# Weight parts of the GLA and sparse stages made by ScalarE and VectorE instead of GpSimd

## The diff under test

GpSimd's two loops are gone. In the GLA stage ScalarE makes the nine high parts and VectorE the nine low parts, at places between their other work (`split()`), the ninth of each at the end of the stage. In the sparse stage the first six slots are split by ScalarE and VectorE, three of them before the steps and three in steps 0, 1 and 3; in every step VectorE makes the low parts of the step's slots between `factor(s - 1)` and `add_output(s - 2)`. No load and no product moves.

```diff
--- before.py
+++ after.py
@@ -908,12 +908,6 @@
                         load(sp, s)
                     clear(sp, used)
 
-                @block.gpsimd
-                def _(pool):
-                    for s in block_slots("gla", "kv", SPLITS_AHEAD):
-                        high(pool, s)
-                        low(pool, s)
-
                 @block.tensor
                 def _(pe):
                     def keys_turned(t):
@@ -1011,22 +1005,36 @@
                             b = wait_bank(act, SK[half], i)
                             empties(act.copy(sk[:, i, half * HALF:(half + 1) * HALF], b[:, :]), SK[half], i)
 
-                    for t in range(3):
-                        keys_out(t)
+                    parts_ = iter(block_slots("gla", "kv", SPLITS_AHEAD))
+
+                    def split():
+                        s = next(parts_, None)
+                        if s is not None:
+                            high(act, s)
+
+                    keys_out(0)
+                    split()
+                    keys_out(1)
+                    split()
+                    keys_out(2)
                     act.wait_ge(hx_ok, 4)
                     act.activation(hu[:, :], hu[:, :], ACT.Sigmoid, scale=GELU_SCALE).then_inc(hsig, 1)
-                    for t in range(3, 5):
-                        keys_out(t)
+                    keys_out(3)
+                    split()
+                    keys_out(4)
                     act.wait_ge(hid_turned, 1)
                     act.copy(hgT[:, :, :].rearrange("p a n -> p (a n)"), bank[4][:, 0:4 * NCMP]).then_inc(hgt_ok, 1)
-                    for t in range(5, OWN):
-                        keys_out(t)
+                    keys_out(5)
+                    split()
+                    keys_out(6)
                     act.wait_ge(kc_full, 1)
                     act.copy(vcn[:, :], bank[4][0:NCMP, ND:2 * ND])
                     act.copy(kcr[:, :], bank[4][0:NCMP, 0:ND]).then_inc(kcs, 1)
                     logs_and_exps(act)
                     croots.guess(act)
+                    split()
                     product_out(0)
+                    split()
                     act.wait_ge(o_full, 1)
                     act.copy(o[:, :], bank[5][:, :]).then_inc(o_out, 1)
                     act.wait_ge(o_out, 1)
@@ -1036,12 +1044,23 @@
                     oroots.guess(act)
                     act.wait_ge(kct_full, 1)
                     act.copy(kcraw[:, 0:NCMP], bank[4][0:64, 0:NCMP]).then_inc(kct_out, 1)
+                    split()
+                    split()
                     act.wait_ge(o_turned, 1)
                     act.copy(oG[0][:, :, :].rearrange("p h c -> p (h c)"), bank[4][:, :]).then_inc(oh, 1)
                     product_out(1)
+                    for s in parts_:
+                        high(act, s)
 
                 @block.vector
                 def _(dve):
+                    parts_ = iter(block_slots("gla", "kv", SPLITS_AHEAD))
+
+                    def split():
+                        s = next(parts_, None)
+                        if s is not None:
+                            low(dve, s)
+
                     dve.tensor_copy(hx[:, :], bank[7][0:NCMP, :]).then_inc(hx_ok, 1)
                     dve.memset(sTm[:, :, :], 0.0).then_inc(zero_ok, 1)
                     dve.memset(kcraw[:, NCMP:64], 0.0).then_inc(zero_ok, 1)
@@ -1171,6 +1198,11 @@
             highs[FIRST_OWN - 2].append(split_here[1])
             for n, s_ in enumerate(split_here[2:]):
                 highs[FIRST_OWN + n * (N + 2 - FIRST_OWN) // len(split_here[2:])].append(s_)
+            first_splits = list(range(block_end["gla"] + SPLITS_AHEAD["gla"], late))
+            highs[0].insert(0, first_splits[3])
+            highs[1].insert(0, first_splits[4])
+            highs[3].insert(0, first_splits[5])
+            assert len(first_splits) == 6
             cb_table = [at(f"cb_table{i}", x, [P, S]) for i, x in enumerate((X + 16, X + 20, X + 24, X + 53))]
             cb_in = [sem(f"d_cb_in{i}") for i in range(4)]
 
@@ -1204,13 +1236,6 @@
                     load_table(table[h % 2], h, t_in[h % 2])
                     if h % 2:
                         slots_in((0, 3, 7, len(todo))[h // 2])
-
-            @block.gpsimd
-            def _(pool):
-                for s in block_slots("nsa", "gla", SPLITS_AHEAD):
-                    if s < late:
-                        high(pool, s)
-                    low(pool, s)
 
             @block.tensor
             def _(pe):
@@ -1363,9 +1388,12 @@
 
                 act.wait_ge(g_turned, 1)
                 act.copy(grev[:, :], bank[TURN][:, 0:24]).then_inc(g_ok, 1)
+                high(act, first_splits[0])
                 act.wait_ge(ex_in, 16)
                 act.copy(expandb[:, :], expandf[:, :]).then_inc(ex_ok, 1)
                 for n, (br, a, m) in enumerate(KEYS):
+                    if n == 3:
+                        high(act, first_splits[1])
                     act.wait_ge(k_turned, n + 1)
                     b, cols = bank[SCORES[n % 2]], slice(a * P, (a + m) * P)
                     act.copy(kH[br][0:64, cols], b[0:64, 0:m * P]).then_inc(kh, 1)
@@ -1377,6 +1405,7 @@
                     act.wait_ge(q_turned, n + 1)
                     act.copy(qS[0:64, 4 * n:4 * n + 4, :],
                              bank[SCORES[n]][0:64, :].rearrange("p (h c) -> p h c", h=4)).then_inc(q_high, 1)
+                high(act, first_splits[2])
                 for s in range(N + 2):
                     if s == 3:
                         taken(turn_of["pen"])
@@ -1433,6 +1462,7 @@
                     src = bass.AP(full_.tensor, full_.offset + CMP_BLOCK - 1, [list(full_.ap[0]), [CMP_STRIDE, NCMP]])
                     dve.tensor_copy(cbias[:, h, 0:NCMP], src).then_inc(cb_out, 1)
 
+                low(dve, first_splits[0])
                 low_keys(0)
                 nroots.refine(dve)
                 dve.tensor_tensor(nqh, nqh, with_dim(nroots.r, 2, ND), ALU.mult).then_inc(nq_ok, 1)
@@ -1444,11 +1474,13 @@
                     cmp_bias(h)
                 low_keys(2)
                 low_keys(3)
+                low(dve, first_splits[1])
                 for n in range(2):
                     dve.wait_ge(q_high, n + 1)
                     dve.tensor_tensor(qS[64:128, 4 * n:4 * n + 4, :], bank[SCORES[n]][0:64, :].rearrange("p (h c) -> p h c", h=4),
                                       qS[0:64, 4 * n:4 * n + 4, :].bitcast(F32), ALU.subtract).then_inc(q_low, 1)
 
+                low(dve, first_splits[2])
                 for h in range(4, NH):
                     cmp_bias(h)
 
@@ -1534,6 +1566,8 @@
                         choose()
                     if 2 <= s <= N:
                         factor(s - 1)
+                    for s_ in highs[s]:
+                        low(dve, s_)
                     if s >= 2:
                         add_output(s - 2)
                 dve.wait_ge(oh, 1)
```

## What the kernel has to compute

```python
h = _rms(x, ln_mix_g[l])
proj = h @ w_in[l]                                # 1024 x 8088 weights
(gq, gk, gv, ga, gr, sq, sk, sv, nq, nkc, nvc, nks, nvs, nkw, nvw, ngate, mgate) = split(proj)
o_gla = _gla(gq, gk, gv, ga, gr, ...)             # 4 heads of 128, decayed linear attention
o_sb = _stick_breaking(sq, sk, sv)                # 4 heads of 128
o_nsa = _nsa(nq, nkc, nvc, nks, nvs, nkw, nvw, ngate, ...)   # 8 heads of 64
g_a, g_b, g_c = split(sigmoid(mgate))
merged = g_a * (o_gla @ w_br_gla) + g_b * (o_sb @ w_br_sb) + g_c * (o_nsa @ w_br_nsa)
x = x + merged @ w_out
x = x + square(relu(_rms(x, ln_mlp_g) @ w_up)) @ w_down

def _nsa(...):                                    # per block of 128 queries
    p = masked_softmax(q @ k_cmp.T * scale + bias)        # 63 compressed keys
    o_cmp = p @ v_cmp
    sel = top_8(block scores from the sum of p over heads, forced blocks)
    o_slc = softmax(q @ k[sel].T * scale + bias) @ v[sel]
    o_win = softmax(q @ k[last 512].T * scale + bias) @ v[last 512]
    return g0 * o_cmp + g1 * o_slc + g2 * o_win
```

## Where the time went without the edit

| | |
|---|---|
| time, median of 3 runs | 594.58 us (593.6 to 597.19) |
| the profiled execution | 594.21 us |
| its span, slowest core (core 7) | 592.3 us (cores: 579.5 to 592.3) |
| TensorE busy | 532.4 us, 90% |
| VectorE busy | 355.0 us, 60% |
| ScalarE busy | 304.4 us, 51% |
| GpSimd busy | 108.0 us, 18% |
| mean granted TensorE clock of core 7 | 0.965 |

### One profiled run, no edit

How to read it: one execution, slowest core, us unless ns; L and a number is a source line. 1 busy time by engine, 2 the same in 40 slices (tenths; PEclk the granted TensorE clock), 3 DMA queues, 4 the chain that set the end, 5 groups by cost and what they waited for, 6 DMA issues and landing times.

```text
span 592.3 us, 6992 instructions; the slowest of 8 cores (579.5 to 592.3 us)
## 1 busy us (share of the span) xinstructions
PE 532.4 (90%) x2621; PEld 430.1 (73%) x2621; DVE 355.0 (60%) x459; ACT 304.4 (51%) x438; POOL 108.0 (18%) x56
## 2 busy tenths in 40 slices
PE   0996979999999999988699999998899789999977
PEld 0995846676887888866578787777787567887656
DVE  2435398542332602565564537627998899888883
ACT  2763664734320123140143366669787768677771
POOL 1000000000000945735322117771000000000000
PEclk9997987999999999997799999999999999999988
DMA  8983425788431422178006138557797889999970
GB/s 198 304 288 118 108 88 144 240 240 239 117 106 37 115 72 72 35 160 288 18 13 167 52 113 281 158 146 218 217 309 224 274 269 292 306 325 319 323 260 36
DMA packets 57181, 107.93 MB, mean 182 GB/s; under 512 B 6003, under 2 KB 12403, under 8 KB 57148
## 3 DMA queue, kind: packets, MB, share of 16 engines
q1 hardware_dynamic: 57148, 107.49, 59.9%
HBM read 105.87 MB, written 0.56 MB: 180 GB/s over the span
## 4 chain that ended last, share of the span: by engine, by line
PE 26%; DMA 13%; DVE 11%; ACT 3%; issue 3%; SPq 1%; ACTq 0%; DVEq 0%
PE bank L282 13%; DMA stage<-w_down 7%; DVE wl L259 6%; DMA cb_table<-bias_rev 4%; PE bank L1295 4%; PE bank L1280 2%; DMA stage<-w_up 2%; PE bank L1254 1%; ACT wh L247 1%; PE bank L1256 1%; PE bank L1258 1%; PE bank L1606 1%; SPq L230 1%; PE bank L1630 1%; DVE ssp L1726 1%
## 5 line engine op out<-in xcount | busy, mean ns | idle before, releaser
L247 ACT CAST wh<-stage 128x1024 fp32r<-128x1024 f32 (+1 forms) x145 | 148.1, 1042 | 91.8 <-PE bank L282 50.0
L259 DVE TENSOR_TENSOR wl<-stage,wh 128x1024 fp32r<-128x1024 f32 (+1 forms) x128 | 151.9, 1215 | 66.4 <-ACT wh L247 65.8
L282 PE MATMUL bank<-wh,hH 128*128 128x512 f32 (+2 forms) x272 | 112.0, 412 | 22.0 <-DVE hL L762 14.3
L282 PE MATMUL bank<-wh,hL 128*128 128x512 f32 (+2 forms) x272 | 106.5, 392 | 0.0
L282 PE MATMUL bank<-wl,hH 128*128 128x512 f32 (+2 forms) x272 | 106.3, 391 | 0.0
L259 POOL TENSOR_TENSOR wl<-stage,wh 128x1024 fp32r<-128x1024 f32 x32 | 77.1, 2419 | 47.9 <-ACT wh L247 46.8
L282 PEld LDWEIGHTS bank<-wh,hH 128*128 128x128 f32 x272 | 54.4, 200 | 32.9 <-DVE hL L762 14.2
L245 POOL TENSOR_TENSOR wh<-stage,one 128x1024 fp32r<-128x1024 f32 x15 | 29.0, 1934 | 246.1 <-POOLq L504 190.6
L282 PEld LDWEIGHTS bank<-wl,hH 128*128 128x128 f32 x272 | 53.9, 198 | 9.9
L282 PEld LDWEIGHTS bank<-wh,hL 128*128 128x128 f32 x272 | 54.5, 200 | 7.5
L282 PE MATMUL bank<-hH,wh 128*128 128x512 f32 x128 | 51.0, 398 | 0.3 <-ACT gv L678 0.3
(11 more groups left out here) (314 smaller groups left out, 842.3 us busy)
## 6 DMA issues: line engine op xcount, KB each, us to landing
stage<-w_in SPq DMA_DIRECT2D x72, 512.0 KB, 4.9
stage<-w_up SPq DMA_DIRECT2D x32, 512.0 KB, 12.7
stage<-w_down SPq DMA_DIRECT2D x32, 512.0 KB, 12.7
xt<-xt SPq DMA_DIRECT2D x8, 512.0 KB, 11.2
xrow<-x SPq DMA_DIRECT2D x8, 512.0 KB, 12.4
table<-bias_rev SPq DMA_DIRECT2D x8, 512.0 KB, 5.9
stage<-w_out SPq DMA_DIRECT2D x8, 512.0 KB, 6.1
cb_table<-bias_rev SPq DMA_DIRECT2D x6, 512.0 KB, 11.8
```

Source lines behind the costliest of these rows:

```text
L247: ins = eng.copy(dst, src)
L259: eng.tensor_tensor(WL[x_.part][:, :, 0:n], stage[x_.stage][:, :, 0:n], WH[x_.part][:, :, 0:n].bitcast(F32), ALU.subtract).then_inc(w_low[ ...
L282: last = pe.matmul(dst, lhs, rhs, start=(j == 0 and n == 0), stop=(j == g.nslots - 1 and n == 5))
```

## Timing with the edit

The kernel now needs 9.6% more time.

The changed kernel takes 649.7 and 654.5 us against 594.2 us: ratio 1.096, 95% interval 1.087 to 1.106, slower by about 57 us.

A forecast was written before the change was run, and what follows sets the result against it. TensorE was taken to set the pace between about 195 and 400 us. The terms 5.6 + 2 + 20 gave 28 us, less a little where two units hide part of a wait: 621 us predicted, range 609 to 631.

The forecast's parts named there:

- The end of the GLA stage: Ninth pair of weight parts stands behind ScalarE's last copy, which before ended the stage: about +2.3 us with the handover.
- The start of sparse attention: Later keys and queries and VectorE's low part before `cmp_normal` bring probabilities at 294 instead of 288.3; sum to here +5.6 us.
- The waits for the output: Steps 10 to 18: low parts stand before `add_output(s-2)`, which TensorE's next values wait for; 0.9 to 3.4 us each, about 20 together.
- step 14: Last low part to 381.9, output at 382.2, but the values had started at 379.79: +2.3 us.
- The 2 us forecast for steps 1 to 8: Sparse attention's steps 1 to 8 lose about 2 us, added to the 5.6 before them.
- The strongest way to the other side: Values' wait mostly hidden, and VectorE, freed of stretched instructions beside GpSimd, shortens the chain by more than the boundary costs: 591 us.

## Afterwards

### Why the prediction was wrong: right direction and mechanism, no term for the clock

The forecast was 621 us (609 to 631), 28 us slower, from a sum of three terms: 5.6 us to the start of sparse attention, 2 in its first steps, 20 in the later ones. Measured were 57 us more (650 and 655 against 594 us).

**Main cause.** The low parts of sparse attention's later weight slots (what is left of a weight beside its rounded high part) stand on VectorE before `add_output(s - 2)` and behind ScalarE's high parts, and TensorE's next product of probabilities and values waits for that output. On the core that was slowest before, TensorE stood still for it 25.9 us in eleven waits. The gaps cost nearly as much again: for the same matmuls of the loop TensorE needed 128.6 instead of 108.6 us, and from 345 us on its mean granted clock was 0.79 instead of 1.00. With only these low parts given back to GpSimd the kernel took 597.95 us (ratio 1.006 to the original), and the loop over the steps of sparse attention 111.7 us against 111.1 originally and 155.7 in the changed kernel (means of the eight cores).

**The end of the GLA stage: right.** Forecast +2.3 us for the ninth pair of weight parts behind ScalarE's last copy; measured +2.2 us on every core. TensorE had no wait to lose in that stage, and faster parts gained nothing.

**The start of sparse attention: too high.** Forecast was that the compressed probabilities come 5.6 us later, GLA's end included; they came 2.3 us later on the core that was slowest before (first turning at 290.8 instead of 288.5 us), and over the eight cores the stretch from GLA's end to there grew by only 0.8 us in the mean (single cores differ by some us; 0.1 to 1.3 us in the four further kernels with the same start). The two new waits were there (6.13 us of ScalarE for an unlanded weight, `cmp_normal`, which makes the compressed probabilities, behind a low part), but the shift of the queries was 3.4 us instead of 4.8 and the products of step 0 ran at a better clock (0.89 instead of 0.77 from 270 to 285 us), so the pair of buffers that VectorE's low part needed came free at 284.9 and not at 288 us. From there VectorE's chain took 3.7 us, close to the 3.5 in the sum, instead of the 6.1 us beside a working GpSimd.

That relief is real: a product that took 2.09 us beside GpSimd took 0.68 us alone. The original shows it too: on four of its cores GpSimd had just ended when this product began, and there it took 0.68 us. The Trainium skill, page "GPSIMD Engine Reference", section "1. Specifications", says that GpSimd's interfaces to SBUF are shared with VectorE, with contention for VectorE instructions with two SBUF inputs; the two durations agree. In most of the steps these instructions stood off TensorE's path, so little of it was earned.

**The waits for the output: right, a little low.** Forecast were 20 us in steps 10 to 18, read step by step from high parts, low parts and the start of the values: measured 23.8 us there, 1.1 to 4.4 us in each. In step 14 the forecast was 2.3 us, and 2.5 us was measured. The 2 us forecast for steps 1 to 8 are two waits, 2.1 us. The waits don't shrink from step to step because, by the kernel's order, ScalarE's exponential and high parts start from a turning that TensorE does only after the wait before.

**What failed: the sum counted the waits as if the matmuls between them kept their speed.** It had no term for the granted clock, although the original's profile showed it: 0.77 from 270 to 300 us, where TensorE waited several times, longest for the compressed probabilities, 1.00 in the later steps. The rows of the original for these two stretches (start and end, length, busy us and instructions of TensorE, its weight loads, VectorE, ScalarE, GpSimd; granted clock, DMA share, GB/s):

```profile
270.00:285.00 15.00, 12.50 (x54) 10.09 (x51) 9.68 (x14) 1.74 (x3) 9.41 (x5) 0.77 0.71 234
285.00:300.00 15.00, 11.50 (x51) 9.45 (x52) 6.42 (x9) 4.86 (x9) 4.88 (x4) 0.77 0.01 1
```

In the changed kernel after waits of 1.7 to 4.4 us in most of the steps the matmuls of 512 columns started 0.43 instead of 0.23 us apart, which is 1.2 instead of 2.4 GHz. That this is caused by the gaps, and isn't a second effect of the change, was shown by filling them: with ten unread matmuls ahead of each of the last nine waits, and every wait kept, the stretch's clock went from 0.79 to 0.98, the loop from 155.7 to 141.5 us and the kernel to 633.0 us, though TensorE did 21 us of useless work. This is the missing term: 20 us of busy time by the trace. On the core that was slowest before, filling took 19 of them back (109.4 us for the loop's own matmuls), and fillings and idle time together were 3 us longer than the waits had been, since some fillings were longer than the wait that they covered. The Trainium skill, page "TensorE: Matmul & The Clock Gate", section "HAM oscillation — how this bites in real kernels", describes the pattern for waits on transfers: bursts of matmuls with waits between them start each time at the throttled clock, so that the transition is paid over and over. The trace agrees, with 0.43 us between matmuls, at once or within a few of them, behind waits of 1.8 us and more on cores 1 and 7; here what is waited for is VectorE's `add_output`. It isn't so behind every shorter wait: after the one of 1.14 us core 1 fell to the lower level and core 7 did not.

**The load on VectorE is not the cause.** With the same low parts on VectorE behind `add_output` instead of before it the loop took 121.1 us and the kernel 606.4 us; one step later still, when their high parts were long there, the loop took 116.0 us (kernel 607.6 us). So of the 44.6 us by which the loop grew, 34.6 hang on the order of two statements, and about 5 more went when the low parts no longer stood right behind ScalarE's high parts; some 5 remain, with VectorE's work and a product that then waited 2.1 us for its low part, and the runs don't divide them.

**The strongest way to the other side**, that the wait for the output is mostly hidden and VectorE's relief worth more than the later end of the GLA stage, did not come: the relief is there, the hiding isn't.

**The sum as measured**, on the mean of the cores: GLA stage +2.2, start of sparse attention +0.8, loop +44.6 (24.4 of idle and 20.3 of busy time at the lower clock), stick-breaking and MLP unchanged within 1 us. The projections ahead, which the change doesn't touch, came out 1.5 us longer in the profiled execution. Together that is 49 us on the mean core. The slowest of eight lost more, in good part because the clock cost differs by core: the loop took 152.0 to 161.2 us, where it was 110.1 to 111.4 us before, with nearly the same idle time on all. On the core that was slowest after, the loop grew by 49.7 us, the start of sparse attention by 3.4 and what follows the loop by 3.8; for the last two no run gives the cause.

### What to carry to other kernels

Work moved from an idle engine into an in-order queue costs what stands behind it there, not what it takes: ask first which statement behind it another engine waits for, and for what the moved work itself waits. VectorE was busy 39% of the stretch in which its place in the order lost the time. And where a change opens regular gaps on TensorE, price the gap twice: once as idle time, and once as matmuls at half the clock behind it; here that was 24.4 and 20.3 us in the mean of the cores.

### What the runs showed of the hardware

Waits of mostly 1.7 to 3 us, one in nearly every step of 8 to 11 us, held the mean granted clock of a 102 us stretch at 0.79, while in the original single waits of 0.5 to 1.05 us left it at 1.00. With the low parts behind the output four waits of up to 2.1 us, and little other idle time, went with 0.90. Ten matmuls between two constants in each of nine gaps, read by nobody, kept it at 0.98 and made the kernel 19 us faster than without them. The length of a wait alone doesn't tell what follows. In the changed kernel the same wait of 1.14 us was followed by ten small matmuls in 2.24 us on core 1 and in 1.30 us on core 7. Behind the same wait of 1.65 us in step 8 of core 7 the matmuls of 512 columns started 0.43 us apart in the changed kernel and 0.23 us apart in the one with filled gaps, whose program up to there is the same.
